# Weights stored in their load blocks, and the adaLN products in four column groups of TensorE

## The edit

Every weight is stored by the host in the shape of its load block, 128 rows of 8 KB (2 KB for the keys), so a partition's share of a block is one run of memory; before, it was eight runs of 1 KB for the 256-column blocks and for `pool_mix`, and 16 of 512 B for the two gate matrices. The two gate matrices are one load now. The adaLN product of a block still has eight matmuls of 256 columns, over the eight slices of the features. The stationary matrix is padded from 9 to 32 columns, and slice `k` writes to the group of 32 PSUM partitions `k % 4`, so each group sums two slices. VectorE copies all 128 partitions without a bias. The turning step is a matmul with `fold`, four 32x9 identities stacked, which turns the rows and adds the four partial sums; the bias is then added by VectorE in the turned form, from `bias_t`. For `g2` the bias lies in the first 9 rows of a 128-row tile and `select` repeats its pattern in every group.

```diff
-            sp.dma_start(c_t[:, :, :], A["c_t"]).then_inc(c_in, 16)
-            sp.dma_start(b_ada, A["b_ada"][:, 0:5 * D].broadcast_to([NR, 5 * D])).then_inc(bias_in, 16)
-
-            sp.dma_start(g2_rows[:, :], A["b_ada"][:, 5 * D:].broadcast_to([NR, D])).then_inc(bias_in, 16)
+            sp.dma_start(silu_c[:, :, :], A["c_t"]).then_inc(c_in, 16)
...
-                    c = (COLS.get(kind, 0) + b) * WB
-                    src = A[name][:, :, c:c + WB]
-                    dst = slot.rearrange("p (k n) -> p k n", k=KT)
+                    src, dst = A[name][COLS.get(kind, 0) + b], slot
...
-                for k in range(KT):
-                    ins = nc.tensor.matmul(bank[0:NR, 0:WB], silu_c[:, k, :], w[:, k, :], start=k == 0, stop=k == KT - 1)
+                for half in range(2):
+                    for j in range(4):
+                        k = 4 * half + j
+                        ins = nc.tensor.matmul(bank[QUAD * j:QUAD * (j + 1), 0:WB], silu_c[:, k, :], w[:, k, :], start=half == 0, stop=half == 1)
...
-                    ins = nc.tensor.transpose(bank[:, (j - first) * NR:(j - first + 1) * NR], mod_rows[:, j * P:(j + 1) * P], ident[0:NR, 0:NR])
+                    ins = nc.tensor.matmul(bank[:, (j - first) * NR:(j - first + 1) * NR], mod_rows[:, j * P:(j + 1) * P], fold[:, :], start=True, stop=True)
...
-                elif kind == "modT":
-                    bank = take(("modT", 0, b))
-                    rows = mod_t[:, 2 * KT * b:(2, 5)[b] * KT, :].rearrange("p a r -> p (a r)")
-                    nc.scalar.activation(rows, bank[:, 0:(2, 3)[b] * KT * NR], ACT.Copy).then_inc(taken["modT"], 1)
...
                 if i < 20:
-                    dst = mod_rows[:, i * WB:(i + 1) * WB]
-                    bias = b_ada[:, i * WB:(i + 1) * WB]
+                    V.tensor_copy(mod_rows[:, i * WB:(i + 1) * WB], bank[:, 0:WB]).then_inc(taken["ada"], 1)
                 else:
-                    dst = bias = g2_rows[:, (i - 20) * WB:(i - 19) * WB]
-                V.tensor_tensor(dst, bank[0:NR, 0:WB], bias, ALU.add).then_inc(taken["ada"], 1)
+                    dve.wait_ge(bias_in, 16)
+                    part = g2_rows[:, (i - 20) * WB:(i - 19) * WB]
+                    V.tensor_tensor(part, bank[:, 0:WB], part, ALU.add).then_inc(taken["ada"], 1)
...
-                dve.wait_ge(taken["modT"], which + 1)
+                bank = take(("modT", 0, which))
...
+                mark(V.tensor_tensor(mod_t[:, first:end, :], turned, bias, ALU.add), taken["modT"], which + 1)
...
+    def blocks(a):
+
+        w = rows(a).reshape(KT, P, -1, WB)
+        return np.ascontiguousarray(w.transpose(2, 1, 0, 3).reshape(-1, P, KT * WB))
```

More of the change, by code:

```diff
@@ L38 @@
 NW, NSLOT, NBANK = 3, 8, 6
+QUAD = 32
 PAIRS = TOPK // 2
@@ L296, in cols @@
             return region(name, KT * n).rearrange("p (k n) -> p k n", k=KT)
-        mod_rows = arena[0:NR, place["xc"]:place["xc"] + 5 * D]
-        b_ada = arena[0:NR, place["conv"]:place["conv"] + 5 * D]
+        mod_rows = arena[:, place["xc"]:place["xc"] + 5 * D]
         weights = sb("weights", [P, NW, KT * WB])
@@ L302, in trunk @@
         tok0 = sb("tok0", [P, 4, D])
-        g2_rows = sb("g2_rows", [NR, D])
+        g2_rows = sb("g2_rows", [P, D])
         final_norm = sb("final_norm", [P, D])
@@ L307, in trunk @@
         ident2 = sb("ident2", [P, NS])
-        select = sb("select", [NR, 2, P])
+        select = sb("select", [P, 2, P])
         inv_count = sb("inv_count", [P, len(WINDOWS), 16])
@@ L312, in trunk @@
         zeros = sb("zeros", [1, P])
-        c_t = sb("c_t", [P, KT, NR])
-        silu_c = sb("silu_c", [P, KT, NR])
+        silu_c = sb("silu_c", [P, KT, QUAD])
+        fold = sb("fold", [P, NR])
+        bias_t = sb("bias_t", [P, 5 * KT])
         mod_t = sb("mod_t", [P, 5 * KT, NR])
@@ L390, in trunk @@
             "v_tile", "v_read", "yfin", "ysq", "ymean", "ystd", "yready", "tails", "out_done"))
-        N_CONST = 6
+        N_CONST = 8
         def sizes(g):
@@ L450, in load_weights @@
                 slot = weights[:, n % NW, :]
[L451 to L455, removed]
-                if kind == "keytop":
[L457 to L461, removed]
+                if kind == "keytop":
+                    src, dst = A["keys_t"][b], slot[:, 0:4 * NKEYS]
+                elif kind in ("rgig", "mix"):
+                    src, dst = A[{"rgig": "w_rgig", "mix": "pool_mix"}[kind]], slot
                 else:
                     name = {"ada": "w_ada", "bb": "w_branch_b", "ba": "w_branch_a", "out": "w_out", "q": "w_q"}.get(kind, "w_in")
-                    c = (COLS.get(kind, 0) + b) * WB
-                    src = A[name][:, :, c:c + WB]
-                    dst = slot.rearrange("p (k n) -> p k n", k=KT)
+                    src, dst = A[name][COLS.get(kind, 0) + b], slot
                 sp.dma_start(dst, src).then_inc(weight_in[n % NW], 16)
@@ L475, in _ @@
                     sp.dma_start(state_lru, A["state_lru_t"]).then_inc(state_in, 16)
+                    sp.dma_start(g2_rows[:, :], A["g2_bias"]).then_inc(bias_in, 16)
             sp.wait_ge(tails, 2 * 4)
@@ L540, in block_of @@
                 n = BLOCK_NO[unit]
-                seen = sum(16 * (1 + (u[0] == "rgig")) for m, (u, _) in enumerate(BLOCKS[:n + 1]) if m % NW == n % NW)
-                pe.wait_ge(weight_in[n % NW], seen)
+                pe.wait_ge(weight_in[n % NW], 16 * (n // NW + 1))
                 return weights[:, n % NW, :]
@@ L736, in _ @@
         def _(act):
-            for dst, name in ((vecs, "vecs"), (ident, "ident"), (ident2, "ident2"), (select, "select"), (inv_count, "inv_count"), (iota16, "iota16")):
+            for dst, name in ((vecs, "vecs"), (ident, "ident"), (ident2, "ident2"), (select, "select"), (inv_count, "inv_count"), (iota16, "iota16"), (fold, "fold"), (bias_t, "bias_t")):
                 act.dma_start(dst[:], A[name]).then_inc(const_in, 16)
             act.wait_ge(c_in, 16)
-            nc.scalar.activation(silu_c[:, :, :], c_t[:, :, :], ACT.Silu).then_inc(silu_done, 1)
+            nc.scalar.activation(silu_c[:, :, :], silu_c[:, :, :], ACT.Silu).then_inc(silu_done, 1)
             act.wait_ge(centered, 1)
@@ L992, in begin @@
                 V.tensor_tensor(sp_tmp[:, 0, :], sp_tmp[:, 0, :], lam, ALU.min).then_inc(centered, 1)
-                dve.wait_ge(bias_in, 32)
                 softplus()
@@ L999, in ada @@
                 if i < 20:
-                    dst = mod_rows[:, i * WB:(i + 1) * WB]
-                    bias = b_ada[:, i * WB:(i + 1) * WB]
-                else:
-                    dst = bias = g2_rows[:, (i - 20) * WB:(i - 19) * WB]
-                V.tensor_tensor(dst, bank[0:NR, 0:WB], bias, ALU.add).then_inc(taken["ada"], 1)
+                    V.tensor_copy(mod_rows[:, i * WB:(i + 1) * WB], bank[:, 0:WB]).then_inc(taken["ada"], 1)
+                else:
+                    dve.wait_ge(bias_in, 16)
+                    part = g2_rows[:, (i - 20) * WB:(i - 19) * WB]
+                    V.tensor_tensor(part, bank[:, 0:WB], part, ALU.add).then_inc(taken["ada"], 1)
             def coefficients(which):
-                dve.wait_ge(taken["modT"], which + 1)
+                first, end = (0, 2 * KT) if which == 0 else (2 * KT, 5 * KT)
+                bank = take(("modT", 0, which))
+                turned = bank[:, 0:(end - first) * NR].rearrange("p (k r) -> p k r", r=NR)
+                bias = bias_t[:, first:end].rearrange("p (k o) -> p k o", o=1).broadcast_to([P, end - first, NR])
+                mark(V.tensor_tensor(mod_t[:, first:end, :], turned, bias, ALU.add), taken["modT"], which + 1)
                 scale = mod_t[:, 8 + 24 * which:16 + 24 * which, :]
@@ L1393 @@
     n = np.arange(P)
-    select = np.zeros((NR, 2, P), np.float32)
-    select[n % NS // ST, 0, n] = 1.0
-    select[SB, 1, :] = 1.0
+    select = np.zeros((4, QUAD, 2, P), np.float32)
+    select[:, n % NS // ST, 0, n] = 1.0
+    select[:, SB, 1, :] = 1.0
+    fold = np.tile(np.eye(QUAD, NR, dtype=np.float32), (4, 1))
+    c_rows = np.concatenate([np.asarray(c_sample), np.asarray(c_prompt)])
+    c_rows = np.concatenate([c_rows, np.zeros((QUAD - NR, D), c_rows.dtype)])
+    shift = np.asarray(b_ada).reshape(6 * KT, P)
+    g2_bias = np.zeros((P, D), np.float32)
+    g2_bias[0:NR] = np.asarray(b_ada).reshape(6, D)[5]
     counts = np.minimum(np.arange(16)[None, :] + 1, np.array(WINDOWS)[:, None])
@@ L1400 @@
         "x_t1": features_first(xp[GROUP_P[0]:]),
-        "c_t": features_first(np.concatenate([np.asarray(c_sample), np.asarray(c_prompt)])),
+        "c_t": features_first(c_rows),
+        "fold": fold, "bias_t": np.ascontiguousarray(shift[0:5 * KT].T), "g2_bias": g2_bias,
         "state_pool_t": features_first(rows(state_pool)),
@@ L1405 @@
         "vecs": np.ascontiguousarray(np.stack([features_first(v) for v in vectors], axis=1)),
-        "keys_t": np.ascontiguousarray(rows(sub_keys).reshape(2 * HEADS, NKEYS, P).transpose(2, 0, 1).reshape(P, -1)),
```

(15 more changed lines are left out.)

## The computation

```python
mod = silu(c) @ w_ada + b_ada                       # 9 x 1024 @ 1024 x 6144
sh1, sc1, g1, sh2, sc2, g2 = split(mod, 6)
h = rmsnorm(x, norm1) * (1 + sc1) + sh1
mix = mixer_block(h, ...)                           # w_in, pool_mix, w_rg, w_ig, w_branch_a, w_branch_b, w_out
x = x + g1 * mix
h = rmsnorm(x, norm2) * (1 + sc2) + sh2
q = h @ w_q                                         # 8 heads, two halves
idx, gsm = top 16 of 128 x 128 experts per head     # product keys
wts = gsm * gelu(h . expert_u[idx])
x = x + g2 * sum(wts * expert_v[idx])               # 128 experts per token
y = rmsnorm(x, final_norm)
```

## Where the time went without the edit

| | |
|---|---|
| time, median of 3 runs | 2135.28 us (2131.8 to 2135.64) |
| the profiled execution: its own time, and its span | 2127.44 us, 2125.6 us |
| mean granted TensorE clock | 0.938 |
| PE (TensorE matmuls) busy | 1784.9 us (84%) |
| DVE (VectorE) busy | 1317.7 us (62%) |
| ACT (ScalarE) busy | 737.1 us (35%) |
| all DMA | 730.55 MB, mean 344 GB/s |
| adaLN matmuls, 128*9 by 128x256, x384 records | 86.7 us busy, 388 ns mean |
| VectorE's dots, first and last start | 322.6 us, 2106.2 us |
| idle time of VectorE ahead of its dots, for gathered rows | 496.2 us |

### One profiled run, no edit

The page is one execution under the profiler, slowest core; times in us unless marked ns, Lnnn a source line. Parts: engine busy times, 40 slices in busy tenths (PEclk is TensorE's granted clock), DMA queues, the critical chain, the costliest instruction groups (busy, mean ns, idle before and its releaser), DMA issues. The chain is left out here.

```text
span 2125.6 us, 17749 instructions
## 1 busy us (share of the span) xinstructions
PE 1784.9 (84%) x5400; PEld 937.3 (44%) x5400; DVE 1317.7 (62%) x2943; ACT 737.1 (35%) x1862; POOL 692.5 (33%) x619
## 2 busy tenths in 40 slices
PE   7999996999768899988769888888787778777776
PEld 3699983454324455545325433333333323222222
DVE  1352258799956756664875677777777545454454
ACT  1162024433377552234332233334333323222222
POOL 0000012122212333332233445444444544545442
PEclk9999998999878999999779989998989999999999
DMA  9766669799856999988888899999999999999996
GB/s 282 258 200 209 199 207 386 273 336 333 293 194 246 364 388 382 368 318 311 302 339 326 350 410 417 414 421 368 413 418 414 421 422 397 416 422 422 422 422 263
DMA packets 203610, 730.55 MB, mean 344 GB/s; under 512 B 12971, under 2 KB 126004, under 8 KB 129661
## 3 DMA queue, kind: packets, MB, share of 16 engines
q0 software_dynamic: 83088, 604.54, 70.8%
q1 hardware_dynamic: 119044, 122.34, 17.6%
q10 hardware_dynamic: 1394, 2.66, 0.3%
HBM read 726.43 MB, written 3.06 MB: 343 GB/s over the span
## 5 line engine op out<-in xcount | busy, mean ns | idle before, releaser
L502 POOL DMA_INDIRECT t_uv_rows<-in_expert_uv,t_step_idx x576 | 676.8, 1175 | 1092.3 <-POOLq L501 977.4
L1302 DVE CUSTOM_DVE_ANT_0 t_uv_rows<-t_uv_rows,t_arena 128x1024 f32<-128x1024 f32 x384 | 465.7, 1225 | 356.4 <-DMA t_uv_rows<-in_expert_uv,t_step_idx 353.5
L598 PE MATMUL bank<-t_arena,t_weights 128*128 128x192 f32 (+1 forms) x2560 | 645.7, 411 | 16.3 <-ACT t_arena L766 6.7
L682 PE MATMUL v_sum<-t_uv_rows 128*128 128x512 f32 x772 | 435.0, 647 | 195.5 <-ACT t_uv_rows L881 195.5
L598 PEld LDWEIGHTS bank<-t_arena,t_weights 128*128 128x128 f32 x2560 | 453.0, 192 | 214.1 <-issue 67.6
L683 PE MATMUL v_sum<-t_uv_rows 128*128 128x512 f32 x772 | 417.1, 623 | 0.0
L869 ACT ACTIVATE t_gelus<-t_dots 128x2 f32<-128x2 f32 x288 | 58.5, 203 | 995.3 <-DVE t_dots L1302 995.0
L682 PEld LDWEIGHTS v_sum<-t_uv_rows 128*128 128x128 f32 x772 | 145.2, 202 | 431.4 <-ACT t_uv_rows L881 292.7
L1302 DVE CUSTOM_DVE_ANT_0 t_uv_rows<-t_uv_rows,t_tok 128x1024 f32<-128x1024 f32 x192 | 231.3, 1223 | 146.3 <-DMA t_uv_rows<-in_expert_uv,t_step_idx 142.7
L683 PEld LDWEIGHTS v_sum<-t_uv_rows 128*128 128x128 f32 x772 | 155.5, 201 | 201.8 <-issue 201.8
L690 PE MATMUL v_sum<-t_uv_rows,t_ident 128*128 128x512 f32 (+1 forms) x190 | 114.1, 686 | 76.4 <-DVE t_uv_rows L1310 76.4
(11 more groups left out here) (173 smaller groups left out, 1139.2 us busy)
## 6 DMA issues: line engine op xcount, KB each, us to landing
t_weights<-in_w_in SPq DMA_DIRECT2D x40, 1024.0 KB, 5.9
t_weights<-in_w_ada SPq DMA_DIRECT2D x24, 1024.0 KB, 5.5
t_weights<-in_w_q SPq DMA_DIRECT2D x16, 1024.0 KB, 5.6
t_uv_rows<-in_expert_uv,t_step_idx POOLq DMA_INDIRECT x576, 9.8
t_weights<-in_w_branch_a SPq DMA_DIRECT2D x8, 1024.0 KB, 9.7
t_weights<-in_w_branch_b SPq DMA_DIRECT2D x8, 1024.0 KB, 8.4
t_weights<-in_w_out SPq DMA_DIRECT2D x8, 1024.0 KB, 8.1
t_weights<-in_keys_t SPq DMA_DIRECT2D x20, 256.0 KB, 7.4
```

The source lines that it names most:

```text
L502: pool.indirect_dma_start(out=uv_rows[:, k % NSLOT, :], out_offset=None, in_=A["expert_uv"], in_offset=bass.IndirectOffsetOnAxis(ap=step_i ...
L598: ins = nc.tensor.matmul(bank[:, 0:n], w[:, k, j * P:(j + 1) * P], src[:, k, :], start=k == 0, stop=k == KT - 1)
L682: nc.tensor.matmul(v_sum[0:m, 0:512], diag_of(t, k), v_row(k)[:, 0:512], start=False, stop=False)
L1302: ins = V.tensor_tensor_reduce(out=u_row(k), in0=u_row(k), in1=h2_rows(t), scale=1.0, scalar=0.0, op0=ALU.mult, op1=ALU.add, accum_out=dot ...
```

## A guess before measuring

TensorE was taken to limit the opening, then, once its blocks got quicker, the loads. Savings of 21 us at the projection, 5 for blocks 20 and 21 and 6 among group 0's pairs sum to 32, giving 2103 us, range 2088 to 2122.

## Measured

New time over old: 0.9971, so close to no change.

The changed kernel takes 2128.09 us (median of 14 runs, 2121.78 to 2131.72) against 2134.41 us (14 runs, 2129.66 to 2138.83): ratio 0.9971, 95% interval 0.9962 to 0.9981. It is 0.3% faster; I had forecast 2103 us, 1.5%.

What follows compares the result with a forecast made beforehand.

Steps and rivals of the forecast that it cites:

- The four groups do work side by side: Opening adaLN blocks: with four column groups side by side, a block needs some 1 us, 2 at halved clock, not 3.54.
- the loads came 2.48 us apart where 2.6 was forecast: Opening blocks: once the loads bind, at the gathers' 408 GB/s, a block takes 2.6 us.
- time won ahead of the first gather reaches the end: Whole kernel: group 1's pairs, bound by the gathers, start earlier, so the forecast savings reach the end.
- The input projection starts 21 us sooner: Opening: projection starts near 69 us instead of 90.4, with 3 us added for wider turning matmuls; 21 us off the path.
- The blocks end at 62 to 64 us: Opening: twenty blocks and some 3 MB of other loads take about 60 us, with the start 62 to 64 us.
- A colder clock costs 1 us at the projection: Input projection: 1 us added for a colder TensorE clock.
- Blocks 20 and 21 save 5 us ahead of the first gather: On TensorE's path before the first gather: these two blocks fall from 7.08 us to 2, 5 us off.
- Group 0's pairs give 6 us, through cheaper blocks and loads: Group 0's pairs: blocks 22 and 23 and cheaper weight loads give perhaps 6 us; TensorE is itself 0.99 busy there.
- Group 1's pairs merely start earlier: Group 1's pairs: bound by gathers at 408 GB/s, with few weight loads, they only start earlier.
- groups that do not overlap: Opening: a block keeps 3.54 us, turning and clock cost 3 to 5 us, about 2140 us; chance of slower 0.04.

## Review

### Why the prediction was wrong

The forecast was 32 us: 26 us ahead of the first gather and 6 us among group 0's pairs, all of which would reach the end. Measured were 6.3 us. In the profiled executions (that of the kernel before lies 7 us below its median, so stages are compared and not totals) the first dot came 1.7 us later than before, group 0's pairs took 4.9 us longer, and all that was won lay in group 1's pairs, from which nothing had been forecast.

**The main cause of the measured gain** is none that was forecast: it is the depth of the small product that picks each token's g2 row when a tile of tokens is finished. The change made it 128 rows deep, where 9 had been, because the partial sums lie in four groups of partitions. With that alone, on the kernel before, the time was 2123.54 us (ratio 0.9952, 0.9938 to 0.9967). With all of the change but that, g2's partial sums being added by VectorE instead, it was 2137.87 us (1.0023, 1.0001 to 1.0044). The two together are 0.9975, and the whole change measured 0.9971. That the kernel became faster at all, as forecast, is luck.

The starts of VectorE's 576 dots show the same places. The third tile ends between the 321st and the 353rd dot, the fourth between the 449th and the 481st. The changed kernel is 5.7 us behind the kernel before at the 321st dot and 2.1 at the 353rd; 3.2 behind at the 449th and 0.4 ahead at the 481st: 3.6 us won at each end. The kernel before with only the deeper product wins 3.9 and 3.5 us there. The changed kernel with the product cut back to 9 rows loses 7.9 and 1.9 us there against the changed kernel, of the 13.1 us by which its last dot is later.

The timeline of PE in the kernel before, at the end of the fourth tile, shows how:

```profile
1788.31 1.02 PE L683 MATMUL v_sum<-t_uv_rows 128*128 128x512 f32 x2
1789.26 1.98 PE L674 MATMUL v_sum<-t_final_norm,t_zeros 1*128 1x512 f32 x4
1791.08 2.68 PE L706 MATMUL bank<-t_g_rows,t_select 9*128 9x512 f32 x4
1793.55 3.62 PE L674 MATMUL v_sum<-t_final_norm,t_zeros 1*128 1x512 f32 x4
1797.10 2.08 PE L682 MATMUL v_sum<-t_uv_rows 128*128 128x512 f32 x2
1798.97 1.91 PE L683 MATMUL v_sum<-t_uv_rows 128*128 128x512 f32 x2
```

and in the changed kernel:

```profile
1792.42 1.98 PE L665 MATMUL v_sum<-t_final_norm,t_zeros 1*128 1x512 f32 x4
1794.33 1.98 PE L697 MATMUL bank<-t_g_rows,t_select 128*128 128x512 f32 x4
1796.25 1.98 PE L665 MATMUL v_sum<-t_final_norm,t_zeros 1*128 1x512 f32 x4
1798.16 1.12 PE L673 MATMUL v_sum<-t_uv_rows 128*128 128x512 f32 x2
```

Three products follow one another there, 1, 9 and 1 rows deep. During them the clock drops to the lower of its two levels (1.2 of 2.4 GHz): the third takes 3.62 us instead of 1.98, and the sums of the next pairs 2.08 and 1.91 instead of 1.02. These sums free the ring slots of the gathers, so the loads falter: over the 16 us from that product on, the DMA share was 0.68 at the third tile's end and 0.85 at the fourth's, against 1.02 and 1.01 after the change. By my estimate that is 0.34 x 16 + 0.16 x 16 = 8 us of load time in the stage that the loads bind. With the middle product 128 rows deep the same matmul count runs at the full clock. What precedes is the same in both: in the 8 us ahead of the product of the fourth tile TensorE was busy for 6.73 and 6.72 us, at a granted clock of 1.00. The two products of 1 row were left as they are in every run.

The Trainium skill, "TensorE: Matmul & The Clock Gate", Part 1, says that half rate is the default and that activity releases it, with idle time bringing it back. The two levels agree with the traces; but here the level fell with TensorE 16.00 of 16.00 us busy, and what changed it was the depth of one product among its matmuls, at the fourth tile's end with the same 16.00 us busy; the measurement decides.

**What was right.** The four groups do work side by side: a block of adaLN weights fell from 3.54 to 1.07 us (1.94 at half clock), and the loads came 2.48 us apart where 2.6 was forecast. The Trainium skill, "TensorEngine Tiling (Array Packing)", Theoretical Speedup, has up to 4x for a dimension of at most 32; here it is 3.3x. The forecast that time won ahead of the first gather reaches the end held for the most part: with the partial sums added on VectorE the first dot came 9.2 us sooner than in the changed kernel and the time was 7.4 us shorter (5.4 us in the profiled executions).

**The steps that failed:**

1. *The input projection starts 21 us sooner.* It started 3.1 us sooner (87.3, not 69). The forecast allowed 3 us more for the turning. It takes 14.6 us more: 6.96 and 10.38 us instead of 1.12 and 1.62. A transpose of 9 rows became a float32 matmul with a 128x128 stationary matrix and 9 moving columns; it leaves two records where a transpose leaves one, and TensorE, having idled between blocks, stood at half clock (granted 0.50). At such a clock one turn costs 10.38 / 24 = 0.43 us, while the transposes put back cost 2.70 / 24 = 0.11 us. The Trainium skill, "TensorE: Matmul & The Clock Gate", in its glossary under xbus, calls transpose mode 4x faster for FP32; the trace agrees, with 3.8.
2. *The blocks end at 62 to 64 us.* They ended at 76.5. I had summed bytes over the full rate; but the load queue stood still while the first turning and the next products held all three weight slots (DMA share 0.54 and 0.46 from 34.5 to 47 us). That is (0.46 x 6.9) + (0.54 x 5.6) = 6 us of it; the rest lies in waits of 1.8 to 5.9 us for single blocks, whose cause I did not take apart. The turning itself is the smaller part: with the transposes put back (1.84 us for the first turning) the blocks still ended at 74.4 us. So of the 18 us missing at the projection some 13 are the late blocks, and 5 the second turning.
3. *A colder clock costs 1 us at the projection.* The lead of 3.1 us at its start had shrunk to 0.7 us at the second norm (268.2 against 268.9 us), with the clock at 0.69 for the first 7.7 us: about 2.4 us, not 1.
4. *Blocks 20 and 21 save 5 us ahead of the first gather.* TensorE did save them (1.93 instead of 7.08 us), but they had filled the time in which ScalarE norms the activations. TensorE now waits 5.54 us there, and starts again at the low clock (the next transposes took 3.65 us, not 1.94). With that the first dot came 1.7 us later than before.
5. *Group 0's pairs give 6 us, through cheaper blocks and loads.* They gave nothing: these pairs took 780.4 us instead of 775.5, and with the cheaper blocks and loads but the 9-row g2 product the whole kernel gained nothing. The changed kernel falls back from 1.7 to 5.5 us behind within the first 33 dots, and this goes with the layout: in the profiled executions the five kernels with the new layout took 779.8 to 781.9 us for group 0's pairs, the three with the old one 774.0 to 777.2. Which wait does it stays open. So does its share in the medians, as two of those three executions lie 6 to 7 us below the medians of their kernels, and the new layout alone measured 1.0006 (0.9989 to 1.0022).
6. *Group 1's pairs merely start earlier.* They started 6.6 us later (1104.7 against 1098.1 us) and took 7.1 us less, by the g2 product above, which the forecast did not price.

The way to the other side that was named, groups that do not overlap, did not occur either; as far as the traces show, the rest of the change ended slightly slower by the turning, the wait for ScalarE and the longer pairs of group 0.

### What to carry to other kernels

Before splitting a product into partial sums, price the step that joins them at the clock it will run at, and ask whether the step holds the buffers that the next loads need: here it took 14.6 us more and held weight slots meanwhile. A faster engine is worth nothing where it only filled another engine's time. And look at TensorE's clock behind each run of shallow matmuls, even when it never idles: padding one with zero rows costs nothing in its own time (four records took 1.98 us at the full clock at 1 row and at 128) and here brought more than the whole change; the changed kernel, which has the padded product, with the partial sums of the opening blocks added on VectorE gave 2120.69 us, the best of these runs.

### What the runs showed of the hardware that was not expected

- The granted clock falls under matmuls of 1 and 9 rows though TensorE is busy without a gap: 0.68 over 16 us with 9 rows, 1.00 with 128, at the same two places. At the end of the second tile, where dense products of 128 rows surround the step, it was 1.00 in either kernel. At the end of the first it was 0.79 and 0.87, where the gathers did not bind (DMA share 0.37 in both).
- A float32 transpose of 9 rows costs about a quarter of a float32 matmul with a 128-column stationary matrix and 9 moving columns, both at the low clock (0.11 and 0.43 us).
- 128 partitions in 8 KB runs instead of 1 KB runs brought weight blocks from 3.0 to 2.5 us apart where loads bind, but alone, with TensorE the limit of the opening, they did not move the time (1.0006). In every profiled kernel that had them, the first 33 dots, where weight loads and gathers share the DMA engines, took 3.7 to 6.4 us longer than in the kernel before; in the two others without them 0.7 and 1.2.
